# Moving both attentions' score products to the middle of a slot, and alternating the banks of the convolution's turns

## The edit

The scores of step s-7 (first attention) and s-94 (second) are issued in the middle of the slot, behind the values, and no longer after the slot's second half between the two turns of the probabilities. The turns of the convolution's chunks 1, 3 and 5 go to banks 6 and 7; chunks 0, 2 and 4 stay in 4 and 5. ScalarE and VectorE read the bank that was claimed.

```diff
@@ conv_turn @@
                 for r in range(RT):
                     key = ("turn", c, r)
-                    claim(key, 4 + r)
+                    claim(key, 4 + 2 * (c % 2) + r)
...
-                        ins = pe.transpose(ps[:, 4 + r, i * P:i * P + P], src, ident)
+                        ins = pe.transpose(ps[:, 4 + 2 * (c % 2) + r, i * P:i * P + P], src, ident)
@@ slot_middle @@
                 if 0 <= s - 10 < 8:
                     values1(s - 10)
+                if 0 <= s - 7 < 8:
+                    tile = 4 * ((s - 7) % 4 // 2) + 2 * ((s - 7) % 2)
...
+                    scores("a1", s - 7, lambda h: q_t[:, tile + h, :], lambda h: k_t[:, tile // 4, :])
                 if 0 <= s - 97 < 4:
                     values2(s - 97)
+                if 0 <= s - 94 < 4:
+                    a = s - 94
...
+                    scores("a2", a, lambda h: qk2_t[:, 2 * (a % 2) + h, :],
+                           lambda h: qk2_t[:, 4 + 2 * (a % 2) + h, :])
                 if s in TURN_AT:
                     conv_turn(TURN_AT[s])
@@ after the slot's second half @@
-                if 0 <= s - 7 < 8:
...
-                    scores("a1", s - 7, lambda h: q_t[:, tile + h, :], lambda h: k_t[:, tile // 4, :])
                 if 0 <= s - 9 < 8:
                     prob_turn("a1", s - 9, 1, logit1)
...
                 if 0 <= s - 96 < 4:
                     prob_turn("a2", s - 96, 0, logit2)
-                if 0 <= s - 94 < 4:
...
                 if 0 <= s - 96 < 4:
                     prob_turn("a2", s - 96, 1, logit2)
@@ ScalarE @@
-                    act.activation(dest, ps[:, 4, :], ACT.Copy).then_inc(*drain_of(("turn", c, 0)))
+                    act.activation(dest, ps[:, bank(("turn", c, 0)), :], ACT.Copy).then_inc(*drain_of(("turn", c, 0)))
@@ VectorE @@
-                    dve.tensor_copy(dest, ps[:, 5, :]).then_inc(*drain_of(("turn", c, 1)))
+                    dve.tensor_copy(dest, ps[:, bank(("turn", c, 1)), :]).then_inc(*drain_of(("turn", c, 1)))
```

More of the change, by code:

```diff
@@ L878, in slot_middle @@
                     values1(s - 10)
+                if 0 <= s - 7 < 8:
+                    tile = 4 * ((s - 7) % 4 // 2) + 2 * ((s - 7) % 2)
+                    if s == 7:
+                        for c in range(2):
+                            for h in range(2):
+                                emptied(pe, ("q", c, h))
+                        emptied(pe, ("kv", 0, 0)), emptied(pe, ("kv", 0, 1))
+                    scores("a1", s - 7, lambda h: q_t[:, tile + h, :], lambda h: k_t[:, tile // 4, :])
                 if 0 <= s - 97 < 4:
                     values2(s - 97)
+                if 0 <= s - 94 < 4:
+                    a = s - 94
+                    if a == 0:
+                        for j in range(4):
+                            emptied(pe, ("qk", j))
+                        emptied(pe, ("v2", 0, 0)), emptied(pe, ("v2", 0, 1))
+                    scores("a2", a, lambda h: qk2_t[:, 2 * (a % 2) + h, :],
+                           lambda h: qk2_t[:, 4 + 2 * (a % 2) + h, :])
                 if s in TURN_AT:
```

## The program it belongs to

```python
# first block, after proj = rmsnorm(x) @ w_in
xbc = silu(depthwise_conv(xbc, conv_w, conv_b))          # 4096 columns, 5 taps
y_ssd = ...                                              # scan over xbc and dt, both directions
logits = einsum(q, k) * 64 ** -0.5 + bias                # banded, 16 heads
p = softmax with one sink logit for each head
y_attn = einsum(p, v) @ w_attn_out
# second block
s = einsum(q, k) * 64 ** -0.5 + bias                     # neighbourhood, 8 heads
o = einsum(softmax(s), v)
```

## Where the time went without the edit

| what | value |
|---|---|
| time, median of 3 runs | 944.51 us (944.46 to 944.52) |
| the profiled execution's own time | 944.48 us |
| its span in the profile | 942.7 us |
| TensorE busy (PE) | 934.5 us, 99% |
| VectorE busy (DVE) | 662.7 us, 70% |
| ScalarE busy (ACT) | 507.3 us, 54% |
| granted TensorE clock | 1.0 |

### One profiled run, no edit

One profiled execution on the slowest core, in us unless ns is written; L12 is line 12 of the kernel. 1 busy time (PEld: TensorE's weight loads), 2 busy tenths in 40 slices (PEclk: granted clock), 3 DMA queues, 4 the chain that ended last, 5 costly groups with the idle time before them and its releaser, 6 DMA issues.

```text
span 942.7 us, 13206 instructions
## 1 busy us (share of the span) xinstructions
PE 934.5 (99%) x5362; PEld 807.1 (86%) x5362; DVE 662.7 (70%) x946; ACT 507.3 (54%) x664; POOL 62.0 (7%) x68
## 2 busy tenths in 40 slices
PE   9999999999999999999999999999999999999998
PEld 7988899988888888888888888899888898888887
DVE  6779789997878764778776446767665758876433
ACT  6457876676555643456554345755643456554331
POOL 1000000023321000000003130000000000000000
DMA  8943233554225475435457955453355445446551
GB/s 307 342 170 120 94 132 134 180 179 156 90 90 160 147 297 210 172 128 205 179 179 233 257 203 199 140 212 129 117 207 182 176 137 220 179 179 224 179 179 45
DMA packets 25277, 166.51 MB, mean 177 GB/s; under 512 B 2986, under 2 KB 3114, under 8 KB 6656
## 3 DMA queue, kind: packets, MB, share of 16 engines
q1 hardware_dynamic: 22464, 156.12, 46.2%
q0 software_dynamic: 2752, 9.54, 3.5%
HBM read 164.57 MB, written 1.08 MB: 176 GB/s over the span
## 4 chain that ended last, share of the span: by engine, by line
PE 85%; DVE 11%; ACT 2%; issue 1%; DMA 0%; SPq 0%; ACTq 0%; DVEq 0%
PE ps L393 53%; PE ps L624 11%; PE ps L626 6%; DVE conv_acc L1666 5%; DVE w_lo L1433 3%; PE ps L821 1%; PE ps L750 1%; PE ps L765 1%; PE ps L424 1%; PE ps L426 1%; PE ps L433 1%; PE ps L512 1%; PE ps L590 1%; PE ps L871 1%; PE ps L830 1%
## 5 line engine op out<-in xcount | busy, mean ns | idle before, releaser
L1433 DVE TENSOR_TENSOR w_lo<-raw,w_hi 128x2048 fp32r<-128x2048 f32 x145 | 331.6, 2293 | 182.0 <-ACT w_hi L1053 181.9
L1053 ACT ACTIVATE w_hi<-raw 128x2048 fp32r<-128x2048 f32 x145 | 275.5, 1905 | 180.5 <-PE ps L393 156.5
L393 PE MATMUL ps<-w_hi,ht 128*128 128x512 f32 (+1 forms) x576 | 181.4, 388 | 0.0
L624 PE MATMUL ps<-ht,w_hi 128*128 128x512 f32 x448 | 158.4, 399 | 0.0
L393 PE MATMUL ps<-ht,w_hi 128*128 128x256 f32 (+1 forms) x816 | 150.6, 286 | 0.0
L393 PEld LDWEIGHTS ps<-ht,w_hi 128*128 128x128 f32 (+1 forms) x816 | 126.2, 190 | 4.1 <-issue 4.0
L393 PEld LDWEIGHTS ps<-w_hi,ht 128*128 128x128 f32 x576 | 107.3, 188 | 22.4 <-issue 1.1
L626 PE MATMUL ps<-ht,w_lo 128*128 128x256 f32 x448 | 125.8, 281 | 0.0
L393 PE MATMUL ps<-ht,w_lo 128*128 128x256 f32 (+1 forms) x408 | 115.2, 282 | 0.0
L393 PE MATMUL ps<-w_lo,ht 128*128 128x512 f32 (+1 forms) x288 | 110.5, 384 | 0.0
L624 PEld LDWEIGHTS ps<-ht,w_hi 128*128 128x128 f32 x448 | 84.2, 188 | 20.9
(11 more groups left out here) (301 smaller groups left out, 1217.5 us busy)
## 6 DMA issues: line engine op xcount, KB each, us to landing
raw<-in_w_stream SPq DMA_DIRECT2D x145, 1024.0 KB, 4.8
bias<-rel_scratch POOLq DMA_DIRECT2D x1, 3072.0 KB, 21.0
bias<-in_rpb POOLq DMA_DIRECT2D x16, 128.0 KB, 8.9
x_first<-in_x_in SPq DMA_DIRECT2D x2, 512.0 KB, 4.1
raw<-in_w_stream SPq DMA_DIRECT2D x2, 512.0 KB, 6.4
gates<-in_gate_bias POOLq DMA_DIRECT2D x4, 256.0 KB, 6.0
gates<-in_gate_bias POOLq DMA_DIRECT2D x2, 512.0 KB, 7.9
x<-in_x_in POOLq DMA_DIRECT2D x1, 1024.0 KB, 5.3
```

The lines of the kernel that those rows point to most:

```text
L393: ins = pe.matmul(o, still, moving, start=first and n == 0, stop=last and n == 2, skip_group_check=True)
L624: pe.matmul(ps[:, b, :], hi[:, c], ht[:, :, k, :], start=opens and kt == 0, stop=False, skip_group_check=True)
L1053: act.activation(split_home(s)[0][:, 0:width(s)], raw[s % RAW_RING][:, 0:width(s)], ACT.Copy).then_inc(hi_ready, 1)
L1433: dve.tensor_tensor(lo[:, 0:width(s)], raw[s % RAW_RING][:, 0:width(s)], hi[:, 0:width(s)].bitcast(F32), ALU.subtract).then_inc(lo_ready, 1)
```

## Measured

Change in run time: +0.38%.

The change made the kernel slower: 947.76 us against 944.51 us (medians of six runs each), a ratio of 1.0038 with a 95% interval of 1.0028 to 1.0048. Of the six executions of the changed kernel four took 947.74 to 947.77 us and two 948.70 and 948.83 us. The trace is of one of the latter two: it took 948.70 us, its span is 946.9 us (942.7 before).

What follows compares the result with a forecast made beforehand. TensorE, busy for 934.5 of 942.7 us, was taken to bound the kernel. A 3.3 us stall less a 0.6 us wait, attentions at zero, gave net 2.7 us: 944.5 + 2.7 = 947.2 us, between 944.7 and 948.2.

Steps and rivals of the forecast that it cites:

- The stall: Convolution, chunk 1's turn into bank 6: TensorE stalls 3.3 us until VectorE's subtraction has read the running sums.
- What the stall brings with it: Convolution, behind chunk 1's turn: the forecast had only the 3.3 us stall and no term for slower work afterwards.
- The wait that goes: Convolution's turns: alternating banks remove their one wait for VectorE's copy, a gain of 0.6 us.
- The attentions: Moved scores: one step between kinds of work dropped, one added, each 0.15 to 0.2 us; sum zero.
- Nothing later makes it up: Behind the convolution's turns: TensorE is nearly always busy until the end, so the net 2.7 us loss stays.

## Review

### Why the prediction was right in its cause, and what it missed

The main cause of the 3.25 us: chunk 1 of the convolution is now turned into PSUM bank 6, where the scan's running sums still lie; TensorE, which works in order, waits 3.29 us for VectorE to read them out, and then runs at half clock for some microseconds. With only the scores moved the kernel took 943.98 us, with only the banks changed 948.44 us, against 944.53 us for the kernel before in the same series.

- **The stall.** Foretold as 3.3 us, from the time at which TensorE came to this turn in the kernel before (150.09 us) and that at which VectorE's subtraction ended there (153.41). The trace shows an idle time of 3.29 us, and a step of 3.46 us in TensorE's delay. Right.
- **What the stall brings with it.** The forecast counted it as idle time only. This is the step that failed: while TensorE waited, its granted clock fell to 0.50, and the turn and much of the next slot ran at it. In the profiled execution, one of the two longer ones, that cost 2.52 us; in a run with the same bank change and the scores in their old place it cost 1.56 us. With 32 useless transposes in the gap the clock stayed at 1.00 and the changed kernel took 946.40 us instead of 947.76.
- **The wait that goes.** Chunk 2's wait for VectorE's copy was put at 0.6 us, the idle time in the list of waits; the delay shrank by 0.86 us. The term was too small. It counts here because the stall has made TensorE the late engine: with the scores moved and the banks alternated so that nothing stalls, the kernel took 944.53 us, 0.55 more than with the scores alone moved, as the gain was lost to a wait for ScalarE (0.5 us) and a longer one for VectorE (1.1 us instead of 0.4).
- **The attentions.** The forecast dropped one change between kinds of work on TensorE (from the scores to a turn of the probabilities), added another (from the values to the scores), gave both the same cost and put the sum at zero. The added one costs nothing in the trace, where the scores behind the values take the 1.06 us that they took before, while the two turns side by side take 0.89 us instead of 1.04: 0.52 us gained in the first attention and 0.12 in the second. The run with the scores alone moved was 0.55 us faster than before. Mis-sized, by 0.6 us.
- **"Nothing later makes it up."** Nearly: of 4.59 us of delay at the scan's first product (L862) 4.35 were left at the third, where TensorE had waited 0.38 us for VectorE in the kernel before. 0.24 us was absorbed.

With 1.56 us for the low clock, taken over from the run with only the banks changed because the median is that of the four shorter executions and the trace is of a longer one, 3.46 + 1.56 - 0.86 - 0.52 - 0.12 - 0.24 = 3.28 us, against the measured 3.25. The forecast of 2.7 us came this close partly by luck: two omissions, the low clock on the one side and the attentions' gain on the other, went against each other.

### What to carry to other kernels

Before a tile is moved to another buffer, look up in the trace who holds that buffer at the new moment and when it is let go; with engines that work in order, "another bank" can mean a longer wait than the one that it was meant to end. Price a stall of TensorE with the slower matmuls behind it, and compare the durations of the same instruction ahead of the stall and after it. A wait that is taken away is worth something only as long as the engine that waited is the last to arrive.

### What the runs showed of the hardware that was not expected

One single idle time of 3.3 us was enough to bring the granted clock to 0.50, in the middle of a kernel whose clock is 1.00 on the mean otherwise. The low stretch is not the same in each execution: it began inside the stall in the changed kernel's trace (151.50 to 152.50 us has a mean of 0.61) and after it, at about 154.0 us, in the trace of the kernel with only the banks changed, and its cost was 2.52 and 1.56 us. All six executions of the changed kernel have a mean clock of 0.996 or 0.998, two at 0.996 and four at 0.998, and the two took 1 us longer than the four. The Trainium skill, "TensorE: Matmul & The Clock Gate", section "What's actually happening", says of a kernel's start that the number of slow matmuls varies from run to run; the two levels of mean clock and the 1 us between their times show the like here, behind a stall.

VectorE's large subtraction (L1433 of the kernel before, 128x2048) took 2.27 to 2.30 us in all six traces where it began ahead of GpSimd's instruction or without one, and 2.46 to 3.9 us in the 25 places where an instruction of GpSimd was already running at its start. GpSimd's product (L2047) next to it took 0.61 us where it began first and 2.61 us where VectorE had begun 0.16 us ahead, in one pair of traces.
